# The loads and stores of the turned first-state matrices on ScalarE's DMA queue instead of the sync engine's

## What was changed

The task load and store become ScalarE's own DMA issues. ScalarE issues loads 0 and 1 after the gates of block 0, and for each task, behind its two copies, first the load of task q + 2 and then, once the copies are done, the store of task q. The load no longer waits for `f_turned` explicitly, since ScalarE has waited for it ahead of the copies. Everything else stays on the sync engine, in the same order.

```diff
@@ sync engine
-            def f_load(q):
-                if q >= 2:
-                    sp.wait_ge(f_turned, q - 1)
-                b, h = divmod(q, 2)
-                sp.dma_start(fpre[:, q % 2], placed_f[b, :, :, 4 * h:4 * h + 4]).then_inc(fpre_in[q % 2], 16)
-
-            def f_store(q):
-                b, h = divmod(q, 2)
-                sp.wait_ge(f_out, 2 * (q + 1))
-                sp.dma_start(f_scratch[b, :, 4 * h:4 * h + 4], ft[:]).then_inc(f_stored, 16)
-
...
             sp.wait_ge(sel_out, 1)
             o_load(0)
             o_load(1)
-            f_load(0)
-            f_load(1)
             for n in range(1, KT):
                 if n >= 2 and n + 2 < KT:
                     w_load(n + 2)
-                for c in range(NCH):
-                    q = turns_after(n, c)
-                    if q is not None:
-                        f_store(q)
-                        if q + 2 < FT:
-                            f_load(q + 2)
                 y_store(n - 1)
                 if n + 1 < KT:
                     o_load(n + 1)
@@ ScalarE
+            def f_load(q):
+                b, h = divmod(q, 2)
+                act.dma_start(fpre[:, q % 2], placed_f[b, :, :, 4 * h:4 * h + 4]).then_inc(fpre_in[q % 2], 16)
+
             def f_evac(q):
                 act.wait_ge(f_turned, q + 1)
                 if q >= 1:
                     act.wait_ge(f_stored, 16 * q)
                 for h in range(2):
                     act.copy(ft[:, 2 * h:2 * h + 2], fb[:, h].rearrange("p (g r n) -> p g r n", g=2, r=2))\
                        .then_inc(f_out, 1)
+                if q + 2 < FT:
+                    f_load(q + 2)
+                b, h = divmod(q, 2)
+                act.wait_ge(f_out, 2 * (q + 1))
+                act.dma_start(f_scratch[b, :, 4 * h:4 * h + 4], ft[:]).then_inc(f_stored, 16)
 
             for c in range(NCH):
                 gates(0, c)
+            f_load(0)
+            f_load(1)
             act.wait_ge(shares, 3 + GROUPS)
```

## What the kernel has to compute

```python
def _attention_mixer(hn, w_in, w_out):
    ...
    z = proj[..., N_ATT_GROUPS * 3 * ATT_WIDTH:]
    ...
    wts = jax.nn.softmax(jnp.stack(lses, axis=0), axis=0)
    o = jnp.einsum('gbsh,gbshd->bshd', wts, jnp.stack(outs, axis=0))
    y = o.reshape(b, s, ATT_WIDTH).astype(hn.dtype) * jax.nn.silu(z)
    return y @ w_out
```

## Where the time went without the edit

| what | value |
|---|---|
| time, median of 3 (lowest to highest) | 2313.18 us (2310.8 to 2318.24) |
| the profiled execution's own time | 2314.49 us |
| its span | 2312.6 us |
| PE busy | 2198.9 us (95%) |
| ACT busy | 817.4 us (35%) |
| busiest slice of 58 us, bytes moved | 298 GB/s |
| load of one task (512 KB), issue to landing, median of 16 | 5.7 us |
| store of one task (512 KB), issue to landing, median of 16 | 4.2 us |

### Its profile

The page is one execution under the profiler, slowest core; times in us unless marked ns, Lnnn a source line. Parts: engine busy times, 40 slices in busy tenths (PEclk is TensorE's granted clock), DMA queues, the critical chain, the costliest instruction groups (busy, mean ns, idle before and its releaser), DMA issues. The chain is left out here.

```text
span 2312.6 us, 36110 instructions
## 1 busy us (share of the span) xinstructions
PE 2198.9 (95%) x13738; PEld 1831.2 (79%) x13738; DVE 1116.2 (48%) x2513; ACT 817.4 (35%) x2092; POOL 886.3 (38%) x1323
## 2 busy tenths in 40 slices
PE   4999999999999999999999997987999999969998
PEld 3788888888888888888888886875888887868886
DVE  6233333334444444443333333445546789987533
ACT  5233333333333333333333334323323332464221
POOL 0666666666666666664111110223001111451200
PEclk9999999999999999999999999998999999989999
DMA  4222222222222222222222222887425568885453
GB/s 167 53 62 85 85 85 85 85 85 85 88 85 85 85 85 85 85 85 86 62 74 82 63 66 88 289 298 268 134 91 160 157 186 235 292 234 206 151 167 109
DMA packets 146571, 292.39 MB, mean 126 GB/s; under 512 B 32992, under 2 KB 87008, under 8 KB 143328
## 3 DMA queue, kind: packets, MB, share of 16 engines
q1 hardware_dynamic: 145968, 288.13, 39.6%
q10 hardware_dynamic: 432, 1.97, 0.2%
HBM read 173.81 MB, written 84.77 MB: 112 GB/s over the span
## 5 line engine op out<-in xcount | busy, mean ns | idle before, releaser
L879 PE MATMUL pj<-hT_hi,w_hi 128*128 128x512 f32 (+1 forms) x1752 | 626.0, 357 | 9.7 <-DVE w_lo L727 7.6
L879 PE MATMUL pj<-hT_hi,w_lo 128*128 128x512 f32 (+1 forms) x1752 | 624.7, 357 | 0.0
L879 PE MATMUL pj<-hT_lo,w_hi 128*128 128x512 f32 (+1 forms) x1752 | 623.5, 356 | 0.0
L626 POOL TENSOR_TENSOR att_sw<-att_sw,att_rope 128x1280 f32<-128x1280 f32 x48 | 201.4, 4196 | 543.3 <-DMA att_sw<-att_t 543.1
L879 PEld LDWEIGHTS pj<-hT_hi,w_hi 128*128 128x128 f32 x1752 | 331.7, 189 | 60.3 <-DVE w_lo L727 10.2
L879 PEld LDWEIGHTS pj<-hT_lo,w_hi 128*128 128x128 f32 x1752 | 331.8, 189 | 45.7
L879 PEld LDWEIGHTS pj<-hT_hi,w_lo 128*128 128x128 f32 x1752 | 331.5, 189 | 44.5
L650 ACT ACTIVATE att_pr<-att_pr,att_stats 128x128 f32<-128x128 f32 (+2 forms) x480 | 213.1, 449 | 276.6 <-DVE att_stats L741 276.6
L688 ACT COPY att_t<-pj 128x512 f32<-128x512 f32 (+1 forms) x216 | 108.1, 508 | 315.6 <-PE pj L879 315.3
L727 DVE TENSOR_TENSOR w_lo<-w_raw,w_hi 128x1024 fp32r<-128x1024 f32 x74 | 96.0, 1297 | 148.7 <-ACT w_hi L639 148.6
L767 DVE TENSOR_TENSOR att_t<-att_t,att_rope 128x1280 f32<-128x1280 f32 x48 | 71.8, 1496 | 196.3 <-DMA att_sw<-att_t 196.3
(11 more groups left out here) (300 smaller groups left out, 3954.7 us busy)
## 6 DMA issues: line engine op xcount, KB each, us to landing
w_raw<-in_w_att_dram SPq DMA_DIRECT2D x72, 512.0 KB, 3.5
att_sw<-att_t SPq DMA_DIRECT2D x192, 160.0 KB, 4.1
o_scratch<-att_o SPq DMA_DIRECT2D x24, 640.0 KB, 5.6
comb_o<-o_scratch SPq DMA_DIRECT2D x24, 640.0 KB, 7.2
placed_f<-att_place SPq DMA_DIRECT2D x8, 1024.0 KB, 4.5
e_scratch<-att_place SPq DMA_DIRECT2D x8, 1024.0 KB, 4.4
comb_fpre<-placed_f SPq DMA_DIRECT2D x16, 512.0 KB, 5.7
f_scratch<-comb_ft SPq DMA_DIRECT2D x16, 512.0 KB, 4.2
```

Source lines behind the costliest of these rows:

```text
L626: pool.tensor_tensor(sw[:], sw[:], rope[:, 1], ALU.mult).then_inc(sin_done, 1)
L879: last = pe.matmul(pj[:, c % 3, 0:n], w[:, which, kt], h[:, kt, lo:lo + n], start=(r == 0), stop=(r == CHUNK_MMS - 1))
```

## On the chip

The edit cost 0.54% of the run time.

| what | before | after |
|---|---|---|
| time, median of 5 (lowest to highest) | 2313.52 us (2310.8 to 2318.24) | 2325.76 us (2322.72 to 2329.08) |
| ratio, 95% interval | | 1.0054 (1.0041 to 1.0067) |
| span of the profiled execution | 2312.6 us | 2323.9 us |
| PE busy | 2198.9 us | 2204.7 us |
| load of one task, landing, median | 5.7 us | 5.1 us |

A forecast was written before the change was run, and what follows sets the result against it. TensorE, 95% busy, was taken to be held by the copy-store loop, with 11.2 us to win. 2.5 - 2 x 0.7 = 1.1 us a block, about 5 over five, less 1 at the start: 4 us, so 2309 us (2302 to 2316).

The forecast's parts named there:

- TensorE is held back in the combination by the loop of copy, store and next copy: In the combination, the loop was said to cost TensorE 11.2 us over five blocks, all the change could win.
- the long one, 11.66 us: Combination, link whose store queues behind three o loads: about 9 us on its own queue, 2.5 us less a block.
- The load ahead of the store adds 0.7 us to each of the two short links: Combination, ScalarE's queue: a 512 KB load takes 1.7 us, partly covered by the copies, leaving about 0.7 us per short link.
- The 1.08 us of the copies were counted as cover for the load: Combination, short links: the copies' 1.08 us were to hide part of the 1.7 us load, leaving about 0.7 us.
- The first two loads at the start of the stage cost 1 us: Start of the stage: the two loads compete with the load of the select matrix, for which 1 us was taken.
- ScalarE's own issue time falls into its waits: ScalarE in the combination: issuing the transfers itself was to fall into its waits; no size was given.
- this rival: Combination: stores delayed 1.7 us or more, long link near 11.5 us, blocks 3 to 4 us longer, about 2322 us; slower 0.09.
- both terms: Combination: 2.5 us won on each block's long link, against about 0.7 us added to each of two short links.
- The two failed steps: Combination: the long link's gain of 2.5 us a block, and the load's cost of about 0.7 us per short link.

## Review

### Why the kernel became slower, and where the prediction failed

The main cause is shown from both sides. The copy, the store of its single buffer and the next copy form a loop, and a block of the combination can't take less than its three turns. In the changed kernel ScalarE issues the load of the next-but-one task only after it has waited for the previous store, 1.07 us ahead of the store of this task. So each 512 KB store but the last two follows a 512 KB load, and that time lies in the loop. With nothing but the load moved ahead of that wait, the kernel took 2309.7 us; with store and load swapped, 2311.3 us; both against 2325.8 us. With everything on the sync engine's queue and the load held back in the same way, it took 2328.2 us, against 2316.2 us with the load ahead of the store but not held.

The time from one copy's start to the next is called a link. A block has three: the first behind the store of its first task, and so on. The stage has five of each, and their sums, read from ScalarE's timeline of each kernel, are these (us):

| kernel | first links | second | third | all 15 |
|---|---|---|---|---|
| before | 52.89 | 24.77 | 25.45 | 103.11 |
| changed | 36.95 | 37.75 | 41.60 | 116.30 |
| ScalarE's queue, store ahead of load | 33.61 | 23.99 | 46.36 | 103.96 |
| the same, first two loads late | 32.79 | 23.91 | 44.54 | 101.24 |
| sync engine's queue, load ahead of store | 52.39 | 21.33 | 30.23 | 103.95 |
| the same, load held | 53.67 | 33.31 | 31.15 | 118.13 |

"Five blocks" below is the stretch from the second gate of block 2 to that of block 7, 102.12 us before and 112.67 us after. The o loads are the three loads of 640 KB of attention results for each block.

Point by point:

- *TensorE is held back in the combination by the loop of copy, store and next copy.* Right. The waits of ScalarE for the store rose from 44.6 to 76.7 us, and they end the idle time before each of the 15 copies that follow a store.
- *A block has three links from copy to copy; the long one, 11.66 us, whose store follows the three o loads in the sync engine's queue, shrinks to about 9 us on its own queue, and the block gains 2.5 us.* This step failed. The long link did shrink, to 6.48 us in the block that was read, and by 15.9 us in sum over five. But the o loads didn't go away, they came to stand beside another store. With the second queue and the store ahead of the load, the first links took 19.3 us less and the third links 20.9 us more, and the five blocks fell from 102.12 only to 100.00 us. With the first two loads late as well they fell to 97.29 us. So the second queue saved 2.1 to 4.8 us where 5 x 2.5 = 12.5 us had been counted.
- *The load ahead of the store adds 0.7 us to each of the two short links, and nothing to the long one.* This step failed too, and it is what makes the kernel slower. With the load ahead, five blocks took 112.67 us; with the store ahead, in the same queue, 100.00 us, so the load cost 12.7 us, 0.84 us for each of the 15 links on average, against the 7 us in sum (10 links of 0.7 us) that were taken off. On the sync engine's queue, where the o loads stay with the first links, the size per short link can be read: the held load took the ten short links from 50.2 to 64.5 us in sum (nine of them have a load ahead), 1.4 us each, twice the 0.7, and left the long ones nearly as they were (52.89 and 53.67 us). The 1.08 us of the copies were counted as cover for the load. Its median landing is 5.1 us, so it is far from done when the store is issued. In the block that was read in the changed kernel, the short links grew from 4.91 and 4.79 us to 7.65 and 8.54 us, partly by the load and partly by the o loads that had moved.
- *The first two loads at the start of the stage cost 1 us.* Their place made no difference: they delayed the issue of the o loads by 2.7 us, but put back behind the select matrix they made VectorE wait 2.2 us longer for the o loads, and the time was 2325.1 against 2325.8 us. That isn't to say that they are free. VectorE's first product with the o loads started 22.5 to 23.3 us after the first gate in all five kernels with the task transfers on ScalarE's queue, and 19.1 to 20.0 us after it in the three with everything on the sync engine, where the two loads stand behind the first o loads. So about 3 us is the nearer size.
- *ScalarE's own issue time falls into its waits.* Right: the store leaves 1.11 us after the copies begin, as before.
- *Slower, if the load ahead delays each store by its full 1.7 us, the long link stays near 11.5 us and the blocks grow by 3 to 4 us, about 2322 us.* Its first half was the way it went, with the blocks growing by 10.55 / 5 = 2.1 us. The long link did not stay, and 3.2 us came from the first part of the stage, which this rival had no term for, so that 2322 lies near 2325.8 us is in part luck. It still deserved far more than a chance of 0.09: the forecast had both terms in hand and set one against the other by an assumed cover.

The two failed steps close the sum of the blocks. 12.5 us gained less 7 us lost would have made them 5.5 us shorter; 2.1 us gained less 12.7 us lost made them 10.55 us longer. Of the 16 us between, 10.4 are the gain that wasn't there and 5.7 the load.

The sum closes in the profiled executions too. The first part of the stage, from its first gate to the second gate of block 2, took 3.2 us longer (41.40 against 38.17 us). 3.2 + 10.55 us in the stage, and about 0.7 us that the attention stage ahead of it took longer, make the 14.5 us by which the next stage begins later (1591.80 to 1606.29). The rest of the kernel took 717.6 us against 720.8. Over all profiled kernels this rest lay between 717.5 and 720.8 us, so the 3.2 us are taken for scatter, not for something given back.

The Trainium skill, "DMA: Bandwidth & Descriptors", section "Queues, rings and completion order", states that on each DMA engine a queue's descriptors are consumed in ring order, and that an engine takes turns between queues packet by packet. The first agrees with the runs here: 2325.8 us with the load held right ahead of the store, 2311.3 us with the load behind it. The second is in line with the kernel in which the second queue alone was left: a store issued 0.7 us after the first of the three o loads in the other queue gave a link of 8.81 us, where one behind them in the same queue had given 11.66 us. How the transfers share an engine within that time, no run here shows.

What stays open: the first part of the stage was about 3 us longer in all five kernels with the task transfers on ScalarE's queue (41.1 to 42.3 us against 38.17). With everything on the sync engine it was 38.5 us once and 40.6 us once. The later start of VectorE's first product goes with the queue in all eight kernels, so scatter is unlikely. That it comes from the two task loads, which on ScalarE's queue go ahead of the first o loads or beside them, is argued: a kernel that issues them on ScalarE's queue only after those o loads have landed wasn't run.

### What to carry to other kernels

When a transfer moves to another engine's queue, look not only at what it shares there but at which instruction of that engine now releases it. In the new place it comes behind every wait of that engine's own program. If a loop has a store in it, as this one has, nothing should be issued to the same queue between the end of the previous turn and that store. Put the store first, or issue the load a good while before. With one buffer in the loop, a 512 KB transfer held right ahead of the store cost 1.4 us in a short link here, where 512 KB at the busiest slice's 298 GB/s are an estimated 1.7 us; don't count the copies as cover for it. And when a store is taken out from behind other traffic, look for where that traffic stands now, and add up the whole block.

### What the runs showed of the hardware

- The same two issues in the same order, on the same queue, cost 16.0 us or nothing depending on when the load is released: right ahead of the store, 1.07 us apart, 2325.8 us; before the wait for the previous store, 1.7 to 6.8 us apart, 2309.7 us.
- A second queue brought little by itself. With the store ahead of the load and the first two loads not at the start of the stage, the kernel took 2310.8 us against 2312.5, ratio 0.9989 (0.998 to 0.9998).
- A median landing is a poor measure for a loop. The medians of the store were 4.2 us before, 3.8, 5.3 and 4.8 us in kernels of 2316.2, 2311.3 and 2309.7 us, and 5.4 us in the slowest of all (2328.2 us). The length of five blocks ordered them far better: 102.12 us before, then 103.36, 100.00, 100.02 and 116.61 us.
- With more waiting, TensorE also ran at a lower granted clock: 0.98 of full speed before (1472 to 1575 us), 0.96 after (1476 to 1590 us), and it was busy 4.6 us longer over these stretches of five blocks. Since every copy there waited for a store, not for TensorE, this isn't a cause of its own. The stretches in which it did so:

```profile
1476.00:1590.00 114.00, 98.89 (x534) 83.86 (x534) 48.41 (x77) 28.42 (x50) 26.42 (x19) 0.96 0.80 271
```

```profile
1472.00:1575.00 103.00, 94.31 (x531) 81.48 (x530) 41.35 (x76) 28.06 (x50) 26.11 (x19) 0.98 0.86 290
```

The columns are the stretch, its length, the busy time of PE, PEld, DVE, ACT and POOL, the granted clock, the DMA share and GB/s, of the kernel after and of the kernel before.
